# Layer 0 expert stage: the three remainders of a pair of blocks are taken by VectorE in place of GpSimd

## The chip, the cores and the metric

The kernel runs on all eight cores of one Trainium2 chip. The cores do not exchange data; each computes what all cores need of layer 0 for itself and at the end its own share of the output rows. The metric is the device time of the slowest core, in microseconds (us); the median of three runs of the kernel before is 2553.35 us (2549.16 to 2553.4).

The engines of a core are named as in the profile: PE (TensorE, with PEld for its weight loads), DVE (VectorE), ACT (ScalarE), POOL (GpSimd) and SP (SyncE, which here only issues DMAs).

## The reference, cut to what matters

The model is a two-layer decoder over 512 tokens of width 1024. What is changed lies in the expert layer (PEER) of layer 0:

```python
PEER_NKEYS = 128; PEER_N = 128 * 128; PEER_HEADS = 8; PEER_TOPK = 16
def block(xb):                                   # xb: 512 tokens x 1024
    ...                                          # ids, gate: the 128 chosen experts of each token
    hid = jnp.einsum('td,ted->te', xb, u_tab[ids], preferred_element_type=jnp.float32)
    act = (gate * jax.nn.gelu(hid, approximate=False)).astype(xb.dtype)
    return jnp.einsum('te,ted->td', act, v_tab[ids])
```

All arithmetic is float32.

## The kernel before, in words

**Two ways to the same sum.** For 384 of the 512 tokens the stage does the expert sum densely: instead of gathering the chosen rows it multiplies with all 16384 experts, in 128 blocks of 128 experts, with gates that are zero where an expert was not chosen. The last 128 tokens are done by gathering: POOL fetches for each of the 128 choices (steps) one row of the u table and one of the v table per token by indirect DMA (128 x 1024 float32 each), and DVE takes a dot product with the u row and adds the weighted v row to the accumulator.

**The dense part.** For the first 64 blocks ("early") the product with u and its GELU were made in an earlier stage and stored in DRAM; for the other 64 ("late") it is made here. The stage `peer_experts` (name prefix `p0e`) runs over 64 pairs, each of one early and one late block. For a pair j, SP loads the late u block (`u`), the stored early GELU (`ge`), two gate blocks (`g`) and two v blocks (`v`). PE runs `hide(j)` (24 matmuls of 384 columns: h times u, L1813) and two `mix` (18 matmuls of 512 columns each: activations times v, L2256, added up in PSUM over the whole stage).

**Remainders.** To keep float32 accuracy every operand goes to PE as a rounded part (type fp32r) and a remainder (raw minus rounded), in three products: high by high, high by low, low by high. ACT makes the rounded parts (`uTh` L2274, `vh` L2281, `acth` L2286 and L2290). The remainders of the activations (`actl`, L2379 and L2384, 128 x 384) are taken by DVE. The remainders of u (`uTl`, L2322, 128 x 1024, once a pair) and of v (`vl`, L2326, 128 x 1024, twice a pair) are taken by POOL: `low_u` and `low_v`.

**What sets the order.** Each engine runs a list written by hand, and semaphores tie the lists. PE: `mix(2j)`, `hide(j+1)`, `mix(2j+1)`. `hide(j)` waits for `low_u(j)`, `mix(m)` for `low_v(m)` and for the activation's remainder. ACT: splits, rounded activations and `gelu` (L2297, one a pair). DVE: the gate products (`weigh_late`, `weigh_early`, L2357), the activations' remainders, two dot products (L1837; only in the first 46 pairs), a small weight product (L2401, 128 x 2), two weighted adds (L1862). POOL: two u-row fetches (L1830, first 46 pairs), `low_v`, two v-row fetches (L1854), `low_v`, `low_u`. SP loads into rings of 2 `u`, 3 `v`, 4 `g` and 3 `ge` buffers; a load waits until the remainder (or the gate product) of the block that had the buffer is done. The rounded and the remainder buffers of v are three deep (`VS`), of u two.

The following functions are the ones that the change touches, with their callers.

Of the kernel before, what the change touches and what calls it, by code (L numbers as in the profile page):

```python
# [10 lines left out]
ALU = mybir.AluOpType  # L11
# [1786 lines left out]
PAIRS = NKEYS // 2  # L1798
# [360 lines left out]
def peer_experts(nc, c, name, hTh, hTl, acc, x_last, ids, gate, hid_last, weight, u_tab, uT_tab, v_tab, gates, early):  # L2159
# [3 lines left out]
    VS = 3  # L2163
    RAW_U, RAW_V, RAW_G, RAW_E = 2, 3, 4, 3
    with Stage(nc, name) as s:
        u_rows = [s.sb(f"u_rows{i}", [P, D]) for i in range(4)]
        u = [s.sb(f"u{i}", [P, KC, P]) for i in range(RAW_U)]
        uTh = [s.sb(f"uTh{i}", [P, KC, P], F32R) for i in range(2)]
        uTl = [s.sb(f"uTl{i}", [P, KC, P], F32R) for i in range(2)]
# [35 lines left out]
        with s.block() as block:  # L2205
# [61 lines left out]
            @block.scalar  # L2267
            def _(act):
                def split_u(j):
                    act.wait_ge(load_u[j % RAW_U], 16 * (j // RAW_U + 1))  # L2270

                    if j >= 2:
                        act.wait_ge(hid, j - 1)
                    nc.scalar.copy(rows(uTh[j % 2][:]), rows(u[j % RAW_U][:])).then_inc(u_high, 1)  # L2274

                def split_v(m):
                    act.wait_ge(load_v[m % RAW_V], 16 * (m // RAW_V + 1))

                    if m >= VS:
                        act.wait_ge(summed, m - VS + 1)  # L2280
                    nc.scalar.copy(vh[m % VS][:], v[m % RAW_V][:]).then_inc(v_high, 1)  # L2281

                def high_early(j):

                    act.wait_ge(early_gated, j + 1)
                    nc.scalar.copy(act_h[2 * j % 4][:], ge[j % RAW_E][:]).then_inc(early_high, 1)  # L2286

                def high_late(j):
                    act.wait_ge(late_gated, j + 1)
                    nc.scalar.copy(act_h[(2 * j + 1) % 4][:], gel[j % 2][:]).then_inc(late_high, 1)  # L2290

                def gelu(j):

                    act.wait_ge(hid, j + 1)
                    if j >= 2:
                        act.wait_ge(late_low, j - 1)
                    nc.scalar.activation(gel[j % 2][:], hps[j % 2][:], ACT.Gelu).then_inc(gelued, 1)  # L2297

                split_u(0)
                split_v(0)  # L2300
                high_early(0)
                split_v(1)
                split_u(1)
                gelu(0)
                for j in range(PAIRS):
                    split_v(2 * j + 2) if j + 1 < PAIRS else None
                    high_late(j)
                    if j + 1 < PAIRS:
                        high_early(j + 1)
                        gelu(j + 1)  # L2310
                        split_v(2 * j + 3)
                    if j + 2 < PAIRS:
                        split_u(j + 2)
                    if j < DOT_PAIRS:
                        act.wait_ge(dots.dotted, (j + 1) * PER_PAIR)
                        nc.scalar.activation(weight[:, part(j)], hid_last[:, part(j)], ACT.Gelu).then_inc(last_gelued, 1)

            @block.gpsimd
            def _(pool):
                def low_u(j):  # L2320
                    pool.wait_ge(u_high, j + 1)
                    nc.gpsimd.tensor_tensor(rows(uTl[j % 2][:]), rows(u[j % RAW_U][:]), f32(rows(uTh[j % 2][:])), ALU.subtract).then_inc(u_low, 1)  # L2322

                def low_v(m):
                    pool.wait_ge(v_high, m + 1)
                    nc.gpsimd.tensor_tensor(vl[m % VS][:], v[m % RAW_V][:], f32(vh[m % VS][:]), ALU.subtract).then_inc(v_low, 1)  # L2326

                def fetch_u(j):
                    for i in range(j * PER_PAIR, (j + 1) * PER_PAIR):
                        dots.fetch(pool, i)  # L2330

                def fetch_v(j):
                    for i in range(j * PER_PAIR, (j + 1) * PER_PAIR):
                        mixes.fetch(pool, i)

                fetch_u(0)
                fetch_v(0)
                low_u(0)
                low_v(0)
                low_v(1)  # L2340
                low_u(1)
                fetch_v(1)
                for j in range(PAIRS):
                    if j + 1 < DOT_PAIRS:
                        fetch_u(j + 1)
                    if j + 1 < PAIRS:
                        low_v(2 * j + 2)
                    if j + 2 < PAIRS:
                        fetch_v(j + 2)
                    if j + 1 < PAIRS:  # L2350
                        low_v(2 * j + 3)
                    if j + 2 < PAIRS:
                        low_u(j + 2)

            @block.vector
            def _(dve):
                mult = lambda out, g_m: nc.vector.tensor_tensor(out, out, flat(g_m), ALU.mult)  # L2357

                def weigh_early(j):
                    m = 2 * j  # L2360
                    dve.wait_ge(load_e[j % RAW_E], 16 * (j // RAW_E + 1))
                    dve.wait_ge(load_g[m % RAW_G], 16 * (m // RAW_G + 1))

                    if m >= 4:
                        dve.wait_ge(summed, m - 3)
                    mult(ge[j % RAW_E][:], g[m % RAW_G][:]).then_inc(early_gated, 1)
# [9 lines left out]
                def low_early(j):  # L2376
                    dve.wait_ge(early_high, j + 1)
                    a = 2 * j % 4
                    nc.vector.tensor_tensor(act_l[a][:], ge[j % RAW_E][:], f32(act_h[a][:]), ALU.subtract).then_inc(early_low, 1)  # L2379

                def low_late(j):
                    dve.wait_ge(late_high, j + 1)
                    a = (2 * j + 1) % 4
                    nc.vector.tensor_tensor(act_l[a][:], gel[j % 2][:], f32(act_h[a][:]), ALU.subtract).then_inc(late_low, 1)  # L2384

                weigh_early(0)
                low_early(0)
                for j in range(PAIRS):
                    weigh_late(j)
                    if j + 1 < PAIRS:  # L2390
                        weigh_early(j + 1)
                    low_late(j)
                    if j + 1 < PAIRS:
                        low_early(j + 1)
                    if j < DOT_PAIRS:
                        for i in range(j * PER_PAIR, (j + 1) * PER_PAIR):
                            dots.dot(dve, i)

                    if 1 <= j <= DOT_PAIRS:
                        dve.wait_ge(last_gelued, j)  # L2400
                        nc.vector.tensor_tensor(weight[:, part(j - 1)], weight[:, part(j - 1)], gate[:, part(j - 1)], ALU.mult).then_inc(last_weighed, 1)  # L2401
                        dve.wait_ge(last_weighed, j)
                    for i in range(j * PER_PAIR, (j + 1) * PER_PAIR):
                        mixes.mix(dve, i)
# [82 lines left out]
```

## Time and profile before

| what | value |
|---|---|
| median of three runs | 2553.35 us |
| profiled execution: span of the slowest core (5) | 2551.1 us |
| what the median has beside that span | 2553.35 - 2551.1 = 2.25 us |
| PE busy | 2112.0 us (83%) |
| DVE busy | 1759.4 us (69%) |
| POOL busy | 1364.3 us (53%) |
| ACT busy | 751.3 us (29%) |
| spans of the eight cores | 2526.0 to 2551.1 us |

The stage of the change fills about 1235 us to 2125 us of the span. In the page's row of 40 slices (one is 63.8 us) it is slices 20 to 33: first 46 pairs with the gathered dot products, then 18 without. "PEclk" and "clock" are the clock that TensorE was granted, as a share of 2.4 GHz. The page does not give the profiled execution's own device time apart from the span. An "idle before" of an engine with its releaser says what that engine waited for; DMA share is the mean busy share of the core's 16 DMA engines.

### The profile page before, as it was taken

The page shows a single profiled execution, that of the slowest core. Times are in us where ns is not written, and L with a number is a line of the kernel's source. Part 1 is how long each engine was busy: PE and PEld are TensorE (multiplying, and loading weights), DVE is VectorE, ACT ScalarE, POOL GpSimd, SP SyncE. Part 2 cuts the span into 40 slices and gives each one's busy share as a digit, 9 for nine tenths or more (in the row PEclk, how much of TensorE's full clock was granted, in tenths as well). Part 3 has the DMA queues.
Part 4 walks back from the last instruction along what each step waited for, and adds up shares of the span by engine and source line. Part 5 has one row for each costly group of instructions (what it writes and reads, how often), then busy time and mean ns, then how long its engine had stood idle before and what let it go on. Part 6 is the DMA issues. An engine that isn't in the chain of part 4 may idle for free. (4 is left out here: it accounts for less than half of the span.)

```text
span 2551.1 us, 29167 instructions; the slowest of 8 cores (2526.0 to 2551.1 us)
## 1 busy us (share of the span) xinstructions
PE 2112.0 (83%) x10899; PEld 1771.6 (69%) x10899; DVE 1759.4 (69%) x2852; ACT 751.3 (29%) x1281; POOL 1364.3 (53%) x740
## 2 busy tenths in 40 slices
PE   6998788876998889666398889888989994986685
PEld 5885688875888888655377777777778884556332
DVE  3532655525896477899399999999997555337864
ACT  2223233322223333344133333333323332320100
POOL 3340100032346776776499999999997772001350
PEclk8999999988999999999699999999999997985798
DMA  4320000023235766234999999999988774428896
GB/s 117 99 83 1 2 1 1 1 83 99 70 124 178 227 199 196 82 132 149 300 311 301 304 304 299 303 299 309 295 295 267 263 255 122 154 66 280 285 337 237
DMA packets 200875, 473.89 MB, mean 186 GB/s; under 512 B 16512, under 2 KB 122464, under 8 KB 191904
## 3 DMA queue, kind: packets, MB, share of 16 engines
q1 hardware_dynamic: 144720, 231.37, 29.2%
q0 software_dynamic: 46224, 201.87, 23.3%
q10 hardware_dynamic: 9792, 38.80, 4.2%
q8 instruction: 87, 1.43, 0.2%
q14 instruction: 52, 0.43, 0.1%
HBM read 431.88 MB, written 40.11 MB: 185 GB/s over the span
## 5 line engine op out<-in xcount | busy, mean ns | idle before, releaser
L2326 POOL TENSOR_TENSOR p0e_vl<-p0e_v,p0e_vh 128x1024 fp32r<-128x1024 f32 x128 | 327.7, 2560 | 52.7 <-ACT p0e_vh L2281 50.9
L1813 PE MATMUL p0e_hps<-p0h_hTh,p0e_uTh 128*128 128x384 f32 x512 | 178.0, 348 | 106.8 <-POOL p0e_uTl L2322 106.8
L2357 DVE TENSOR_TENSOR p0e_ge<-p0e_ge,p0e_g 128x384 f32<-128x384 f32 x64 | 217.0, 3390 | 36.1 <-DMA p0e_g<-gates 36.1
L2256 PE MATMUL p0e_ops<-p0e_vh,p0e_acth 128*128 128x512 f32 x768 | 237.7, 390 | 1.4 <-DVE p0e_actl L2379 1.3
L2256 PE MATMUL p0e_ops<-p0e_vl,p0e_acth 128*128 128x512 f32 x768 | 237.1, 390 | 0.0
L2256 PE MATMUL p0e_ops<-p0e_vh,p0e_actl 128*128 128x512 f32 x768 | 237.1, 390 | 0.0
L1930 POOL TENSOR_TENSOR p0s_low<-p0s_raw,p0s_high 128x1024 fp32r<-128x1024 f32 x64 | 177.5, 2775 | 109.5 <-ACT p0s_high L2002 109.2
L1813 PE MATMUL p0s_qps<-p0h_hTh,p0s_high 128*128 128x384 f32 x512 | 181.8, 355 | 37.8 <-POOL p0s_low L1930 37.8
L1813 PEld LDWEIGHTS p0e_hps<-p0h_hTh,p0e_uTh 128*128 128x128 f32 x512 | 97.3, 190 | 127.1 <-POOL p0e_uTl L2322 126.4
L1862 DVE SCALAR_TENSOR_TENSOR trunk_h<-p0e_v_rows,p0h_weight,trunk_h 128x1024 f32<-128x1024 f32 x128 | 171.4, 1339 | 9.1 <-DVE trunk_h L1862 0.5
L1813 PE MATMUL p0s_qps<-p0h_hTl,p0s_high 128*128 128x384 f32 x512 | 176.6, 345 | 0.0
L1813 PE MATMUL p0s_qps<-p0h_hTh,p0s_low 128*128 128x384 f32 x512 | 176.3, 344 | 0.0
L1854 POOL DMA_INDIRECT p0e_v_rows<-in_v_dram,p0h_ids x128 | 160.2, 1251 | 27.1 <-issue 21.9
L1813 PE MATMUL p0e_hps<-p0h_hTl,p0e_uTh 128*128 128x384 f32 x512 | 172.7, 337 | 0.0
L1813 PE MATMUL p0e_hps<-p0h_hTh,p0e_uTl 128*128 128x384 f32 x512 | 172.7, 337 | 0.0
L2281 ACT CAST p0e_vh<-p0e_v 128x1024 fp32r<-128x1024 f32 x128 | 134.5, 1051 | 121.0 <-PE p0e_ops L2256 96.9
L2256 PEld LDWEIGHTS p0e_ops<-p0e_vl,p0e_acth 128*128 128x128 f32 x768 | 144.1, 188 | 31.1
L2256 PEld LDWEIGHTS p0e_ops<-p0e_vh,p0e_actl 128*128 128x128 f32 x768 | 144.1, 188 | 30.7
L1830 POOL DMA_INDIRECT p0e_u_rows<-in_u_dram,p0h_ids x92 | 138.9, 1509 | 48.7 <-POOLq L72 29.2
L2256 PEld LDWEIGHTS p0e_ops<-p0e_vh,p0e_acth 128*128 128x128 f32 x768 | 143.1, 188 | 27.7 <-POOL p0e_vl L2326 1.6
L2322 POOL TENSOR_TENSOR p0e_uTl<-p0e_u,p0e_uTh 128x1024 fp32r<-128x1024 f32 x64 | 159.1, 2486 | 0.5 <-ACT p0e_uTh L2274 0.5
L2124 PE MATMUL p0g_bank<-p0g_first,p0g_second 128*128 128x128 f32 x768 | 111.6, 291 | 53.9 <-POOL p0g_first L2106 46.3
(515 smaller groups left out, 5133.2 us busy)
## 6 DMA issues: line engine op xcount, KB each, us to landing
p0e_v<-in_v_dram SPq DMA_DIRECT2D x128, 512.0 KB
p0s_raw<-in_uT_dram SPq DMA_DIRECT2D x64, 512.0 KB
p0e_u<-in_uT_dram SPq DMA_DIRECT2D x64, 512.0 KB
p0e_g<-gates SPq DMA_DIRECT2D x128, 192.0 KB
gdnp_raw<-in_a_w_in_dram SPq DMA_DIRECT2D x16, 1024.0 KB
early<-p0s_gel ACTq DMA_DIRECT2D x64, 192.0 KB
p0e_ge<-early SPq DMA_DIRECT2D x64, 192.0 KB
p0s_raw<-in_peer_w_q_dram SPq DMA_DIRECT2D x8, 1024.0 KB
```

The lines of the kernel that those rows point to most:

```text
L1813: return self.nc.tensor.matmul(out, w[:, k, :], x[:, k, 0:DENSE], start=(i == 0), stop=(i == self.steps - 1))
L1830: self.nc.gpsimd.indirect_dma_start(self.rows[i % self.ring][:], None, self.u_tab, bass.IndirectOffsetOnAxis(ap=self.ids[:, at:at + 1], ax ...
L1854: self.nc.gpsimd.indirect_dma_start(self.rows[i % self.RING][:], None, self.v_tab, bass.IndirectOffsetOnAxis(ap=self.ids[:, i:i + 1], axis ...
L1862: self.nc.vector.scalar_tensor_tensor(self.acc, self.rows[i % self.RING][:], self.weight[:, i:i + 1], self.acc, ALU.mult, ALU.add).then_in ...
L1930: nc.gpsimd.tensor_tensor(uTl[n % 2], u[n % RAWS].rearrange("p (k n) -> p k n", n=P), uTh[n % 2].bitcast(F32), ALU.subtract).then_inc(u_lo ...
L2124: last = nc.tensor.matmul(bank[b][:, m, :], second[r][:, m, :], first[r][:, m, :], start=True, stop=True)
L2256: last = nc.tensor.matmul(ops[t][half][:], lhsT[m % 4][:, at], rhs[m % VS][:, half * BANK:(half + 1) * BANK], start=(m == 0 and n == 0), s ...
L2281: nc.scalar.copy(vh[m % VS][:], v[m % RAW_V][:]).then_inc(v_high, 1)
L2322: nc.gpsimd.tensor_tensor(rows(uTl[j % 2][:]), rows(u[j % RAW_U][:]), f32(rows(uTh[j % 2][:])), ALU.subtract).then_inc(u_low, 1)
L2326: nc.gpsimd.tensor_tensor(vl[m % VS][:], v[m % RAW_V][:], f32(vh[m % VS][:]), ALU.subtract).then_inc(v_low, 1)
L2357: mult = lambda out, g_m: nc.vector.tensor_tensor(out, out, flat(g_m), ALU.mult)
```

## The change

All three remainders of u and v in the stage move from POOL's list into DVE's, with the same operands, the same waits and the same semaphores. POOL keeps only the row fetches. On DVE, `low_v(2j+2)` stands behind the gate products, `low_v(2j+3)` behind the activations' remainders and `low_u(j+2)` behind that, ahead of the dot products. On ACT, the rounding of the second v block (`split_v(2j+3)`) is put ahead of `gelu(j+1)`.

```diff
--- before.py
+++ after.py
@@ -2307,8 +2307,8 @@
                     high_late(j)
                     if j + 1 < PAIRS:
                         high_early(j + 1)
+                        split_v(2 * j + 3)
                         gelu(j + 1)
-                        split_v(2 * j + 3)
                     if j + 2 < PAIRS:
                         split_u(j + 2)
                     if j < DOT_PAIRS:
@@ -2317,14 +2317,6 @@
 
             @block.gpsimd
             def _(pool):
-                def low_u(j):
-                    pool.wait_ge(u_high, j + 1)
-                    nc.gpsimd.tensor_tensor(rows(uTl[j % 2][:]), rows(u[j % RAW_U][:]), f32(rows(uTh[j % 2][:])), ALU.subtract).then_inc(u_low, 1)
-
-                def low_v(m):
-                    pool.wait_ge(v_high, m + 1)
-                    nc.gpsimd.tensor_tensor(vl[m % VS][:], v[m % RAW_V][:], f32(vh[m % VS][:]), ALU.subtract).then_inc(v_low, 1)
-
                 def fetch_u(j):
                     for i in range(j * PER_PAIR, (j + 1) * PER_PAIR):
                         dots.fetch(pool, i)
@@ -2335,22 +2327,12 @@
 
                 fetch_u(0)
                 fetch_v(0)
-                low_u(0)
-                low_v(0)
-                low_v(1)
-                low_u(1)
                 fetch_v(1)
                 for j in range(PAIRS):
                     if j + 1 < DOT_PAIRS:
                         fetch_u(j + 1)
-                    if j + 1 < PAIRS:
-                        low_v(2 * j + 2)
                     if j + 2 < PAIRS:
                         fetch_v(j + 2)
-                    if j + 1 < PAIRS:
-                        low_v(2 * j + 3)
-                    if j + 2 < PAIRS:
-                        low_u(j + 2)
 
             @block.vector
             def _(dve):
@@ -2383,15 +2365,31 @@
                     a = (2 * j + 1) % 4
                     nc.vector.tensor_tensor(act_l[a][:], gel[j % 2][:], f32(act_h[a][:]), ALU.subtract).then_inc(late_low, 1)
 
+                def low_u(j):
+                    dve.wait_ge(u_high, j + 1)
+                    nc.vector.tensor_tensor(rows(uTl[j % 2][:]), rows(u[j % RAW_U][:]), f32(rows(uTh[j % 2][:])), ALU.subtract).then_inc(u_low, 1)
+
+                def low_v(m):
+                    dve.wait_ge(v_high, m + 1)
+                    nc.vector.tensor_tensor(vl[m % VS][:], v[m % RAW_V][:], f32(vh[m % VS][:]), ALU.subtract).then_inc(v_low, 1)
+
+                low_u(0)
                 weigh_early(0)
+                low_v(0)
                 low_early(0)
+                low_v(1)
+                low_u(1)
                 for j in range(PAIRS):
                     weigh_late(j)
                     if j + 1 < PAIRS:
                         weigh_early(j + 1)
+                        low_v(2 * j + 2)
                     low_late(j)
                     if j + 1 < PAIRS:
                         low_early(j + 1)
+                        low_v(2 * j + 3)
+                    if j + 2 < PAIRS:
+                        low_u(j + 2)
                     if j < DOT_PAIRS:
                         for i in range(j * PER_PAIR, (j + 1) * PER_PAIR):
                             dots.dot(dve, i)
```

How one pair stands in DVE's list, with dot products. `p0e_ge` and `p0e_gel` are early and late GELU, `p0e_g` gates, `p0e_actl`, `p0e_vl` and `p0e_uTl` remainders, `trunk_h` the accumulator. Before:

```order
L2357 TENSOR_TENSOR p0e_gel<-p0e_gel,p0e_g 128x384
L2357 TENSOR_TENSOR p0e_ge<-p0e_ge,p0e_g 128x384
L2384 TENSOR_TENSOR p0e_actl<-p0e_gel,p0e_acth 128x384
L2379 TENSOR_TENSOR p0e_actl<-p0e_ge,p0e_acth 128x384
L1837 SCALAR_TENSOR_TENSOR p0e_u_rows,p0h_hid_last<-p0e_u_rows,p0h_x_last 128x1024 x2
L2401 TENSOR_TENSOR p0h_weight<-p0h_weight,p0h_gate 128x2
L1862 SCALAR_TENSOR_TENSOR trunk_h<-p0e_v_rows,p0h_weight,trunk_h 128x1024 x2
```

DVE's list for one pair, after the change:

```order
L2339 TENSOR_TENSOR p0e_gel<-p0e_gel,p0e_g 128x384
L2339 TENSOR_TENSOR p0e_ge<-p0e_ge,p0e_g 128x384
L2374 TENSOR_TENSOR p0e_vl<-p0e_v,p0e_vh 128x1024
L2366 TENSOR_TENSOR p0e_actl<-p0e_gel,p0e_acth 128x384
L2361 TENSOR_TENSOR p0e_actl<-p0e_ge,p0e_acth 128x384
L2374 TENSOR_TENSOR p0e_vl<-p0e_v,p0e_vh 128x1024
L2370 TENSOR_TENSOR p0e_uTl<-p0e_u,p0e_uTh 128x1024
L1837 SCALAR_TENSOR_TENSOR p0e_u_rows,p0h_hid_last<-p0e_u_rows,p0h_x_last 128x1024 x2
L2399 TENSOR_TENSOR p0h_weight<-p0h_weight,p0h_gate 128x2
L1862 SCALAR_TENSOR_TENSOR trunk_h<-p0e_v_rows,p0h_weight,trunk_h 128x1024 x2
```

Three subtractions of 128 x 1024 have come in, all ahead of the pair's gathered work; nothing else has changed its place.

POOL's list from the start of the stage, before (from the second `L1830` row on, one pair):

```order
L1830 DMA p0e_u_rows<-in_u_dram,p0h_ids 128x1024 x2
L1854 DMA p0e_v_rows<-in_v_dram,p0h_ids 128x1024 x2
L2322 TENSOR_TENSOR p0e_uTl<-p0e_u,p0e_uTh 128x1024
L2326 TENSOR_TENSOR p0e_vl<-p0e_v,p0e_vh 128x1024 x2
L2322 TENSOR_TENSOR p0e_uTl<-p0e_u,p0e_uTh 128x1024
L1854 DMA p0e_v_rows<-in_v_dram,p0h_ids 128x1024 x2
L1830 DMA p0e_u_rows<-in_u_dram,p0h_ids 128x1024 x2
L2326 TENSOR_TENSOR p0e_vl<-p0e_v,p0e_vh 128x1024
L1854 DMA p0e_v_rows<-in_v_dram,p0h_ids 128x1024 x2
L2326 TENSOR_TENSOR p0e_vl<-p0e_v,p0e_vh 128x1024
L2322 TENSOR_TENSOR p0e_uTl<-p0e_u,p0e_uTh 128x1024
```

And from the same place after the change:

```order
L1830 DMA p0e_u_rows<-in_u_dram,p0h_ids 128x1024 x2
L1854 DMA p0e_v_rows<-in_v_dram,p0h_ids 128x1024 x4
L1830 DMA p0e_u_rows<-in_u_dram,p0h_ids 128x1024 x2
L1854 DMA p0e_v_rows<-in_v_dram,p0h_ids 128x1024 x2
L1830 DMA p0e_u_rows<-in_u_dram,p0h_ids 128x1024 x2
```

POOL's three subtractions of each pair are gone, and only its fetches are left. PE's list is the same in both kernels.

## Rows read from the trace of the kernel before

**Rows 1.** Cores: span and mean granted TensorE clock of two of the eight.
```profile
core 2: 2549.2 us, clock 0.919
core 5: 2551.1 us, clock 0.934
```

**Rows 2.** Windows, core 5: length; PE, PEld, DVE, ACT, POOL busy; clock; DMA share; GB/s.
```profile
1400.00:1500.00 100.00, 88.42 (x420) 75.90 (x420) 98.14 (x78) 31.48 (x49) 93.79 (x50) 1.00 0.94 303
2000.00:2100.00 100.00, 100.00 (x487) 88.44 (x486) 58.48 (x49) 34.08 (x48) 76.53 (x41) 1.00 0.76 262
1300.00:1900.00 600.00, 533.57 (x2536) 457.95 (x2535) 588.91 (x463) 189.52 (x295) 562.80 (x296) 1.00 0.94 303
```

**Rows 3.** Waits, core 5, 1400 to 1500 us: total us, times, longest.
```profile
PEld p0e_hps L1813 <- POOL p0e_uTl L2322: 13.6, 7, 2.2
PE p0e_hps L1813 <- POOL p0e_uTl L2322: 10.6, 7, 1.8
```

**Rows 4.** Timeline, core 5: start us, us, engine, line, operation, idle before and releaser.
```profile
1410.20 5.59 DVE L2357 TENSOR_TENSOR p0e_ge<-p0e_ge,p0e_g 128x384 f32<-128x384 f32 x1
...
1410.64 2.42 POOL L2326 TENSOR_TENSOR p0e_vl<-p0e_v,p0e_vh 128x1024 fp32r<-128x1024 f32 x1
...
1412.99 2.38 POOL L2322 TENSOR_TENSOR p0e_uTl<-p0e_u,p0e_uTh 128x1024 fp32r<-128x1024 f32 x1
...
1415.42 0.19 PEld L1813 LDWEIGHTS p0e_hps<-p0h_hTh,p0e_uTh 128*128 128x128 f32 x1 [2.17 <-POOL p0e_uTl L2322]
```

**Rows 5.** Timeline of ACT, core 5, late part: two GELUs in a row.
```profile
2001.72 0.49 ACT L2297 ACTIVATE p0e_gel<-p0e_hps 128x384 f32<-128x384 f32 x1 [6.33 <-PE p0e_hps L1813]
...
2014.11 0.49 ACT L2297 ACTIVATE p0e_gel<-p0e_hps 128x384 f32<-128x384 f32 x1 [6.33 <-PE p0e_hps L1813]
```

**Rows 6.** DVE and ACT operations by tile or line, core 5: ns min/median/max, first and last start.
```profile
L802 DVE TENSOR_TENSOR trunk_h<-trunk_h,ln_gain x4: 1211/1218/1226, 2138.4 to 2147.1; 128x1024 f32<-128x1024 f32 x4
...
L2357 DVE TENSOR_TENSOR p0e_gel<-p0e_gel,p0e_g x64: 546/558/2768, 1255.9 to 2113.7; 128x384 f32<-128x384 f32 x64
...
L2401 DVE TENSOR_TENSOR p0h_weight<-p0h_weight,p0h_gate x46: 154/2355/2361, 1278.1 to 1915.0; 128x2 f32<-128x2 f32 x46
...
L1862 DVE SCALAR_TENSOR_TENSOR trunk_h<-p0e_v_rows,p0h_weight,trunk_h x128: 1270/1285/3393, 1262.9 to 2119.2; 128x1024 f32<-128x1024 f32 x128
...
L1837 DVE SCALAR_TENSOR_TENSOR p0e_u_rows<-p0e_u_rows,p0h_x_last x92: 1212/1219/1225, 1260.6 to 1902.7; 128x1024 f32<-128x1024 f32 x92
...
L2281 ACT CAST p0e_vh<-p0e_v x128: 1041/1052/1062, 1246.1 to 2113.6; 128x1024 fp32r<-128x1024 f32 x128
```

**Rows 7.** POOL's row fetches by tile, core 5, the same columns.
```profile
L1854 POOL DMA_INDIRECT p0e_v_rows<-in_v_dram,p0h_ids x128: 933/1093/2017, 1237.8 to 2098.9; - x128
...
L1830 POOL DMA_INDIRECT p0e_u_rows<-in_u_dram,p0h_ids x92: 937/1094/2000, 1235.3 to 1884.9; - x92
```

**Rows 8.** GELU line L2297 in short windows: core 5 twice, then core 2 three times.
```profile
L2297 ACT ACTIVATE p0e_gel<-p0e_hps x2: 493/493/493, 1320.9 to 1335.3; 128x384 f32<-128x384 f32 x2
...
L2297 ACT ACTIVATE p0e_gel<-p0e_hps x3: 492/492/492, 1902.3 to 1927.4; 128x384 f32<-128x384 f32 x3
...
L2297 ACT ACTIVATE p0e_gel<-p0e_hps x2: 492/492/492, 1321.5 to 1335.3; 128x384 f32<-128x384 f32 x2
...
L2297 ACT ACTIVATE p0e_gel<-p0e_hps x1: 493/493/493, 1895.1 to 1895.1; 128x384 f32<-128x384 f32 x1
...
L2297 ACT ACTIVATE p0e_gel<-p0e_hps x10: 490/492/493, 1447.6 to 1575.3; 128x384 f32<-128x384 f32 x10
```

**Rows 9.** Windows with full DMA queues: core 0 and core 4 early, core 5 late.
```profile
1255.00:1265.00 10.00, 8.99 (x37) 7.83 (x38) 8.14 (x10) 4.34 (x6) 8.69 (x6) 0.83 1.00 342
...
1255.00:1265.00 10.00, 9.60 (x48) 8.34 (x47) 9.78 (x11) 4.45 (x7) 8.92 (x6) 1.00 0.95 298
...
2445.00:2485.00 40.00, 28.83 (x62) 11.77 (x61) 19.72 (x40) 1.43 (x7) 17.65 (x16) 0.96 0.99 344
```

**Rows 10.** Windows, core 2: a stretch at a lower granted clock.
```profile
1440.00:1580.00 140.00, 140.00 (x593) 123.79 (x592) 137.38 (x112) 43.76 (x69) 130.49 (x70) 0.81 0.97 304
```

## The prediction

> **What bounds the kernel now.** I first read the cores. All eight end within 25 us of each other, core 5 last and core 2 next, 1.9 us behind it [rows 1]; a gain must come on both. Then the windows. In the part of the stage with gathered dot products, POOL is busy 93.79 of 100 us and DVE 98.14, while PE at full clock is busy 88.42; in the part without them PE is busy without a break [rows 2]. So the first part has another bound than PE. The waits name it: PE's weight load and matmul for `hide` wait for POOL's `uTl`, 7 times in 100 us, which is once a pair, up to 2.2 us each [rows 3]. The timeline shows why POOL is late: it takes the second `vl` and then `uTl`, 2.42 and 2.38 us, and PE starts the moment the second ends [rows 4].
>
> The same rows show where DVE's 98% comes from. Its gate product of 128 x 384 takes 0.55 us undisturbed [rows 6], but 5.59 us here: it ends when POOL's two subtractions are over [rows 4]. The 128 x 2 product takes 0.15 us at best and 2.36 in the median [rows 6]. DVE's busy time is mostly standing behind POOL, so it isn't full.
>
> The period of a pair comes from GELU, one a pair. Between the stage's 6th and 47th, core 5 takes (1902.3 - 1320.9) / 41 = 14.18 us and core 2 (1895.1 - 1321.5) / 41 = 13.99 us [rows 8]. Without dot products it is 2014.11 - 2001.72 = 12.39 us [rows 5], with PE full [rows 2]: PE's own time for a pair. So 1.6 to 1.8 us a pair is to be had, over 41 pairs; the last 17 pairs have nothing to give.
>
> **The change, part by part.** *POOL* loses its three subtractions, 2.42 + 2.42 + 2.38 = 7.2 us a pair [rows 4]. It keeps four fetches of 0.93 to 2.02 us [rows 7], at most 8.1 us a pair, under 12.39, and nothing else waits in its list. Cost: none, hidden by PE. The fetches run at least a pair ahead of their use, by rings of 4 and 6 rows.
>
> *DVE* gets three subtractions of 128 x 1024. The nearest row is a 128 x 1024 product of two SBUF operands, 1.22 us [rows 6]: 3.66 us a pair. Bounds: 1.21 us, undisturbed, and 2.4 us, if each stood behind something as POOL's own do. I take 1.22, since nothing of POOL's that stretched DVE is left. A pair on DVE is then 4 x 0.55 (gates, activation remainders) + 3.66 + 2 x 1.22 (dots) + 0.15 + 2 x 1.285 (adds) = 11.0 us [rows 6], 1.4 us under 12.39. It isn't the bound, but near.
>
> *The waits.* `low_u(j+2)` on DVE now waits for `split_u`, which ACT runs behind `gelu(j+1)`, so behind the end of `hide(j+1)`. Queued behind it on DVE are dots, adds, the next gate products and the remainder that `mix(2j+3)` needs. From the end of `hide(j+1)`: GELU 0.49 [rows 5], split 1.05, subtraction 1.22, dots 2.44, product 0.15, adds 2.57, gate products 1.10, `vl` 1.22, remainder 0.55 [rows 6], together 10.8 us. PE begins `mix(2j+3)` 12.39 us after that point (`mix(2j+1)`, `mix(2j+2)`, `hide(j+2)` lie between). 1.6 us spare: no new wait of PE, as long as DVE is not delayed more than that. The second v split, now ahead of GELU on ACT, waits for `mix(2j)`, done before `hide(j+1)` even begins: cost none, and PE's `hide` covers it.
>
> *What is late next.* Faster pairs ask more of DMA. Core 5 moves 303 GB/s [rows 2], by its period 303 x 14.18 = 4.30 MB a pair; at 12.39 us that would be 347 GB/s. What can it get? Soon after the stage's start, with loads queued up, eight cores read 298 to 342 GB/s over 10 us (mean of the eight 320; rows 9 have the ends); with large rows and full queues late in the kernel core 5 holds 344 over 40 us [rows 9]. At 320 a pair takes 13.4 us, at 344 12.5. The trace has no stretch of this mix at a higher rate, so these are the bounds, with 12.39 below. I take 13.0 us (331 GB/s), the middle.
>
> A rule would leave DMA out of it. The Trainium skill (HBM Reference, Specifications) puts a core's share at about 358 GB/s when both cores of a pair stream; the estimate by that is 4.30 / 0.358 = 12.0 us, under PE's 12.39. No stretch here shows 358 held, so the rows decide, and it speaks only for the PE-bound rival below.
>
> *Clock.* Core 2 has 140 us at a granted clock of 0.81, with PE busy throughout [rows 10]; it costs nothing now, as the pair takes (1575.3 - 1447.6) / 9 = 14.19 us there [rows 8], close to what POOL asks anyway. That is cover which goes: these 10 pairs stay at 14.2. Core 5's clock is 1.00 for all 600 us [rows 2].
>
> *Start and end.* `low_u(0)` gets shorter by 2.4 - 1.2 = 1.2 us [rows 4, 6], and so does `low_u(1)`; bounds 0 (ACT waits for the v loads then) and 4; I take 2. After the last pair nothing changes.
>
> **The sum**, against the profiled execution. Core 2: 31 pairs x (13.99 - 13.0) = 30.7, and 2 at the start: 2549.2 - 33 = 2516. Core 5: 41 x (14.18 - 13.0) = 48.4 and 2: 2501. The slowest is core 2; the median of the runs stands 2.25 us above the profiled span: **2518 us**.
>
> **The rivals.**
>
> *PE-bound: DMA delivers 347 GB/s.* For it: the 40 us at 344, and DMA's share of 0.94 now, not 1. Against: the mix has small pieces, and the eight cores want it at once. Core 2: 31 x (13.99 - 12.39) + 2 = 51.6, so 2500; without the 0.81 stretch 67.6, so 2484.
>
> *DMA-paced, but no 0.81 stretch on the last core.* 41 x 0.99 + 2 = 42.6: 2509. Twice as long a stretch: 21 x 0.99 + 2 = 23: 2528. The far end of the DMA bound, 13.4 us: 31 x 0.59 + 2 = 20: 2531.
>
> *DMA is full already*: its share is 0.94 at 303 GB/s [rows 2]. The pair stays at 14: no change, 2552. Against: PE and POOL do not wait for a load in rows 3, and [rows 9] show more.
>
> *The lower clock holds wherever PE is full (slower).* If a PE that no longer pauses draws a granted clock of 0.81 for the whole stage, every pair takes 14.19 us [rows 8, 10]: on core 2 41 x 0.2 = 8 us more in the first part and 17 x (14.19 - 12.39) = 31 us more in the last, 2588. It turns into a loss once the whole first part and a single late pair are caught. The Trainium skill (TensorE: Matmul & The Clock Gate, Seeing it yourself) states that rule: cores of a die that run dense matmuls together are held at 13/16 of the clock while the load lasts. The trace has the level but not the holding: with PE busy 100 of 100 us the clock is 1.00 [rows 2].
>
> *Fetches hold DVE up (slower).* If each fetch kept DVE waiting for its 1.09 us, a pair would be 11.0 + 4.4 = 15.4 us, 1.4 more than now: about 2609. Against: of the 92 dot products none took over 1.225 us [rows 6], though 92 u and as many v fetches were issued over the same stretch.
>
> **How the numbers follow.** Forecast (DMA-paced around 13.0 with a 0.81 stretch) 0.44; PE-bound 0.24; DMA-paced without the stretch 0.12; longer stretch or 13.4 and beyond 0.05; DMA full already 0.06; lower clock throughout 0.07; fetches hold DVE 0.02. What can be told from no change is about 0.2%, 5 us. Faster: 0.44 + 0.24 + 0.12 + 0.05 = 0.85; same 0.06; slower 0.09. Range 2482 to 2537: from PE-bound without a low clock to a little over the 13.4 us case; left out are no change and both slower cases, with a little below.
>
> **What would show it right or wrong.** In the changed profile: DVE's gate products at 0.55 us throughout; its subtractions at 1.22; DVE busy near 85% in the first part; PE waiting for `uTl` no more. The period by GELU tells the cases apart: 12.4 is PE-bound, 12.7 to 13.4 with waits of ACT for the loads of `u` and `v` is DMA, 14.2 with a clock of 0.81 the clock. DMA over 320 GB/s must show. The forecast is wrong if PE waits for a DVE remainder once a pair, if the fetches grow past 3 us, or if the period stays at 14 at full clock.

## The result, and the profile after

The changed kernel takes 2531.24 us (median of 15 runs) beside 2554.7 us for the kernel before (15 runs). The ratio of the undisturbed executions is 0.9899, with a 95% interval of 0.9879 to 0.992: 1.0% faster, some 26 us. In the experiments medians are sometimes raised by executions in which one die ran at a lower clock, so kernels are compared by that ratio and by their profiles.

Spans of the cores after (core 5 was last before, in [rows 1]; now it is core 6), and behind them core 6 of the kernel before:

```profile
core 2: 2515.2 us, clock 0.931
core 5: 2527.7 us, clock 0.928
core 6: 2530.6 us, clock 0.927
...
core 6: 2543.7 us, clock 0.919
```

First the GELU line, one instruction a pair. The first row is core 5 of the kernel before, all 64 pairs:

```profile
L2297 ACT ACTIVATE p0e_gel<-p0e_hps x64: 485/493/493, 1255.3 to 2113.2; 128x384 f32<-128x384 f32 x64
```

Core 5 after, all pairs, and then the 6th to the 47th:

```profile
L2297 ACT ACTIVATE p0e_gel<-p0e_hps x64: 480/492/493, 1265.0 to 2084.9; 128x384 f32<-128x384 f32 x64
...
L2297 ACT ACTIVATE p0e_gel<-p0e_hps x42: 480/488/493, 1324.5 to 1874.3; 128x384 f32<-128x384 f32 x42
```

The 41 periods of the dot part take 549.8 us, 13.41 a pair, where [rows 8] gave 14.18: 0.77 x 41 = 31.6 us won. The first GELU comes 9.7 us later, the 6th 3.6 us later. From the 47th to the last it is 210.6 us (before 210.9), and the rest of the kernel took 4.9 us more on this core (442.8 instead of 437.9; over the cores it lies between 430 and 443 before and between 435 and 443 after). 31.6 - 3.6 + 0.3 - 4.9 = 23.4 us, the 2551.1 - 2527.7 of core 5.

Core 6, which now sets the time, won only 13.1 us. The first row is the kernel before, the second the changed one:

```profile
L2297 ACT ACTIVATE p0e_gel<-p0e_hps x42: 491/492/494, 1325.0 to 1900.1; 128x384 f32<-128x384 f32 x42
...
L2297 ACT ACTIVATE p0e_gel<-p0e_hps x42: 479/487/493, 1327.1 to 1878.4; 128x384 f32<-128x384 f32 x42
```

It won 23.8 us in the dot part, but its 6th GELU came 2.1 us later, and behind the 47th it lost 8.6 us. Of these, 6.7 us lie behind the stage, in a part that takes 429 to 443 us over the cores and profiles of both kernels, so they are not put down to the change. Over all eight cores the mean period falls from 14.03 to 13.42 us, 25 us in 41 pairs, and the mean span from 2542.1 to 2520.7.

The windows of core 5 after, to be held against [rows 2] (columns as there):

```profile
1300.00:1850.00 550.00, 521.16 (x2468) 454.31 (x2467) 425.50 (x574) 187.86 (x288) 221.25 (x164) 0.98 0.97 317
1900.00:2000.00 100.00, 100.00 (x485) 88.28 (x485) 63.90 (x73) 36.65 (x49) 29.86 (x16) 1.00 0.79 261
```

PE is busy 95% in the dot part (before 89%), DVE has fallen from 98 to 77% although it got three subtractions a pair, and DMA's share is 0.97 at 317 GB/s. 317 x 13.41 = 4.25 MB a pair. The same product over 1300 to 1850 us before is 302 x 14.18 = 4.28: the bytes are the same, and the prediction's 4.30 was a little high.

DVE's and POOL's operations, core 5 (ns min/median/max); the first row is the kernel before, the others are after:

```profile
L2357 DVE TENSOR_TENSOR p0e_ge<-p0e_ge,p0e_g x64: 546/2727/7928, 1243.2 to 2101.8; 128x384 f32<-128x384 f32 x64
...
L2339 DVE TENSOR_TENSOR p0e_ge<-p0e_ge,p0e_g x64: 549/553/560, 1248.4 to 2078.2; 128x384 f32<-128x384 f32 x64
...
L2374 DVE TENSOR_TENSOR p0e_vl<-p0e_v,p0e_vh x128: 1215/1224/1228, 1253.5 to 2081.9; 128x1024 fp32r<-128x1024 f32 x128
...
L2370 DVE TENSOR_TENSOR p0e_uTl<-p0e_u,p0e_uTh x64: 1218/1225/1227, 1244.7 to 2074.0; 128x1024 fp32r<-128x1024 f32 x64
...
L2399 DVE TENSOR_TENSOR p0h_weight<-p0h_weight,p0h_gate x46: 154/157/164, 1292.2 to 1889.3; 128x2 f32<-128x2 f32 x46
...
L1854 POOL DMA_INDIRECT p0e_v_rows<-in_v_dram,p0h_ids x128: 933/1136/1947, 1241.0 to 2066.5; - x128
```

No DVE operation of this core is stretched any more: the gate product never takes over 0.56 us (up to 7.9 before), the 128 x 2 product 0.16. The two gate products and the 128 x 2 product together took 8.3 us a pair before and take 1.3 now: 7.0 us of standing went and 3.7 us of subtractions came. Who waits now, core 5, 1300 to 1850 us (total us, times, longest):

```profile
POOL p0e_u_rows L1830 <- DVE p0e_u_rows L1837: 293.1, 41, 14.9
...
ACT p0e_vh L2281 <- DMA p0e_v<-in_v_dram: 117.6, 49, 7.2
...
DVE p0e_vl L2374 <- ACT p0e_vh L2281: 52.7, 37, 6.9
...
PEld p0e_ops L2256 <- DVE p0e_vl L2374: 33.8, 17, 3.6
...
PE p0e_ops L2256 <- DVE p0e_actl L2366: 28.8, 17, 3.3
```

Read from the row of PEld upwards: PE waits for a v remainder, DVE for the rounding, ACT for the load of v. The remainder is only the last hand in a chain that begins with DMA. The last row has the same origin: on DVE the activation's remainder now stands behind a v remainder, so a late load of v holds that up too. POOL's 293 us are an engine that has run ahead and waits for a free buffer; they cost nothing.

### The profile page after: what moved, and what is told of

The parts are those of the page before. It is cut to its first block and busy times, and to the rows that moved or that the text cites. A ratio compares the mean times of both kernels' runs of the same rounds, so it can differ in the third digit from the quotient of the medians.

```text
span 2530.6 us, 29167 instructions; the slowest of 8 cores (2508.7 to 2530.6 us)
## 1 busy us (share of the span) xinstructions
PE 2117.1 (84%) x10899; PEld 1782.2 (70%) x10899; DVE 1612.8 (64%) x3044; ACT 758.0 (30%) x1281; POOL 896.2 (35%) x548
## 3 DMA queue, kind: packets, MB, share of 16 engines
q0 software_dynamic: 46224, 201.87, 24.6%
## 5 line engine op out<-in xcount | busy, mean ns | idle before, releaser
L2256 PE MATMUL p0e_ops<-p0e_vh,p0e_acth 128*128 128x512 f32 x768 | 244.2, 400 | 32.7 <-DVE p0e_actl L2366 28.1
L1830 POOL DMA_INDIRECT p0e_u_rows<-in_u_dram,p0h_ids x92 | 125.8, 1367 | 372.6 <-DVE p0e_u_rows L1837 328.9
L1854 POOL DMA_INDIRECT p0e_v_rows<-in_v_dram,p0h_ids x128 | 183.6, 1434 | 180.1 <-DVE trunk_h L1862 145.4
L2374 DVE TENSOR_TENSOR p0e_vl<-p0e_v,p0e_vh 128x1024 fp32r<-128x1024 f32 x128 | 156.4, 1222 | 94.8 <-ACT p0e_vh L2281 94.7
L2370 DVE TENSOR_TENSOR p0e_uTl<-p0e_u,p0e_uTh 128x1024 fp32r<-128x1024 f32 x64 | 78.4, 1225 | 150.5 <-ACT p0e_uTh L2274 150.0
L1862 DVE SCALAR_TENSOR_TENSOR trunk_h<-p0e_v_rows,p0h_weight,trunk_h 128x1024 f32<-128x1024 f32 x128 | 164.4, 1284 | 8.8
L2124 PEld LDWEIGHTS p0g_bank<-p0g_first,p0g_second 128*128 128x128 f32 x768 | 94.5, 194 | 71.3 <-POOL p0g_first L2106 58.8
L1813 PEld LDWEIGHTS p0s_qps<-p0h_hTh,p0s_high 128*128 128x128 f32 x512 | 98.3, 192 | 56.3 <-POOL p0s_low L1930 55.8
## 6 DMA issues: line engine op xcount, KB each, us to landing
p0e_v<-in_v_dram SPq DMA_DIRECT2D x128, 512.0 KB, 12.6
p0e_ge<-early SPq DMA_DIRECT2D x64, 192.0 KB, 12.6
```

The costliest lines, as they stand in the source:

```text
L1813: return self.nc.tensor.matmul(out, w[:, k, :], x[:, k, 0:DENSE], start=(i == 0), stop=(i == self.steps - 1))
L1830: self.nc.gpsimd.indirect_dma_start(self.rows[i % self.ring][:], None, self.u_tab, bass.IndirectOffsetOnAxis(ap=self.ids[:, at:at + 1], ax ...
L1854: self.nc.gpsimd.indirect_dma_start(self.rows[i % self.RING][:], None, self.v_tab, bass.IndirectOffsetOnAxis(ap=self.ids[:, i:i + 1], axis ...
L1862: self.nc.vector.scalar_tensor_tensor(self.acc, self.rows[i % self.RING][:], self.weight[:, i:i + 1], self.acc, ALU.mult, ALU.add).then_in ...
L2124: last = nc.tensor.matmul(bank[b][:, m, :], second[r][:, m, :], first[r][:, m, :], start=True, stop=True)
L2256: last = nc.tensor.matmul(ops[t][half][:], lhsT[m % 4][:, at], rhs[m % VS][:, half * BANK:(half + 1) * BANK], start=(m == 0 and n == 0), s ...
```

## The experiments

Theory A: in the dot part, now that POOL's list is out of the way, bytes over the rate at which all eight cores can read (some 318 GB/s each for this mix) set the pair. Theory B: the rings give a load too little lead. Theory C: DVE's longer list or the order delays the pair.

**Half of each v load**, edit of the changed kernel:

```diff
-                    sp.dma_start(v[m % RAW_V][:], v_v[block_of(m)]).then_inc(load_v[m % RAW_V], 16)
+                    cols = D if m < RAW_V else D // 2
+                    sp.dma_start(v[m % RAW_V][:, 0:cols], v_v[block_of(m)][:, 0:cols]).then_inc(load_v[m % RAW_V], 16)
```

> The changed kernel, but after the first three v blocks of the expert stage each v load brings only the first 512 of 1024 columns (the rest of the buffer is old data; the output is therefore not the reference's). Same number of DMAs, same work on every engine, 0.52 MB of 4.3 MB a pair less. Theory A (the eight cores together draw no more than about 320 GB/s each): a pair needs 3.7 MB / 320 = 11.7 us, under PE's 12.39, so the dot part runs at 12.4 to 12.6 a pair instead of 13.45 and the kernel comes to about 2490 to 2500 us. Theory B (rings too short for the time a load takes): also faster, less sure, 2495 to 2515. Theory C (DVE's longer list, or the order of the lists, delays the pair): no change, 2531.

Measured: ratio 0.9764 (0.9677 to 0.9851), profiled at 2479.1 us of span. Core 5, the 42 GELUs of the dot part and the window:

```profile
L2298 ACT ACTIVATE p0e_gel<-p0e_hps x42: 492/492/492, 1306.4 to 1814.3; 128x384 f32<-128x384 f32 x42
...
1300.00:1850.00 550.00, 550.00 (x2667) 486.12 (x2666) 454.63 (x615) 200.84 (x310) 248.08 (x171) 1.00 0.92 295
```

507.9 / 41 = 12.39 us a pair, the same on all eight cores, PE busy 550 of 550 us, with DVE's list unchanged. Theory C falls, and with it every doubt about the 11 us list: it fits under PE.

**A fourth raw v buffer**: `RAW_V` 3 to 4 in the changed kernel.

```diff
-    RAW_U, RAW_V, RAW_G, RAW_E = 2, 3, 4, 3
+    RAW_U, RAW_V, RAW_G, RAW_E = 2, 4, 4, 3
```

> The changed kernel with four instead of three raw v buffers (RAW_V 4), so that each v load is issued half a pair period (6 us) earlier. Theory A (bandwidth): the pair's mean stays at 13.3 to 13.5, only smoother; 2525 to 2532 us. Theory B (too little lead for a load that takes 12.6 us from issue to landing): ACT's waits for v go and the pair comes to 12.4 to 12.7; 2490 to 2505 us. Theory C: no change.

Measured: ratio 0.9925 (0.9885 to 0.9965), the changed kernel's own within the interval. Core 5, GELUs of the dot part:

```profile
L2297 ACT ACTIVATE p0e_gel<-p0e_hps x42: 477/484/493, 1323.5 to 1875.8; 128x384 f32<-128x384 f32 x42
```

552.3 / 41 = 13.47. The time is that of theory A, but the run is a weak test of theory B, as the edit gave little lead. SP's waits on core 5, 1300 to 1850 us, first in the changed kernel, then here (L2219 loads gates, L2223 loads v):

```profile
SPq L2219 <- DVE p0e_gel L2339: 187.6, 39, 9.0
SPq L2223 <- DVE p0e_vl L2374: 71.5, 45, 4.2
...
SPq L2219 <- DVE p0e_gel L2339: 157.2, 38, 8.4
SPq L2223 <- DVE p0e_vl L2374: 32.7, 17, 3.7
```

SP works through its list in order, and a load of v stands behind a load of gates, which waits for DVE's gate product. So the fourth buffer shortened mainly the smaller of two waits: from the issue of a v load to its rounding it is now 17.2 to 18.0 us (medians of the eight cores) where it was 16.1 to 17.0, 1 us more and not the 6 that I had expected. What decides on theory B is the next run.

**Seven eighths of each v load**, the same edit as the first with `D * 7 // 8`.

> The changed kernel, with v loads of 896 of the 1024 columns after the first three blocks (output not the reference's): 0.13 MB of 4.26 MB a pair less. If bytes over a fixed rate set the pair in the dot part, its mean falls in proportion, 13.4 x 4.13 / 4.26 = 13.0 us, and the kernel by 41 x 0.4 = 16 us, to about 2515. If the number of DMAs or their lead decided (the half-load run cut those waits too), a loss of 3% of the bytes would leave the pair at 13.4 and the time at 2531.

Measured: ratio 0.9848 (0.9811 to 0.9885), median 2518.75; its own companion, the changed kernel again on that chip (expected and measured next), 0.9894. Core 6, the slowest here (the eight means run from 12.82 to 13.28 us):

```profile
L2298 ACT ACTIVATE p0e_gel<-p0e_hps x42: 479/486/493, 1324.4 to 1866.9; 128x384 f32<-128x384 f32 x42
```

542.5 / 41 = 13.23; the mean over the cores is 13.07 where 13.0 was worked out. With 3% of the bytes gone, the same number of DMAs and the same rings, the pair falls by 2.6% (2.3% against the repeat). Theory B, a lead too short whatever the bytes, does not give that. The kernels' intervals overlap (this one up to 0.9885, the repeat from 0.9856), so it is mainly the periods that carry this, though all five executions of this one (2517 to 2524) lie below all six of the repeat (2529 and more).

> The changed kernel itself, unedited, beside the two others on one chip. Every theory: 0.99 of the kernel before, the dot part at 13.3 to 13.5 us a pair.

Measured: 2530.72, ratio 0.9894 (0.9856 to 0.9932), periods 13.2 to 13.6.

**The half load in the kernel before**, the counterpart.

> The kernel before, but after the first three v blocks each v load brings only half the columns (output not the reference's): 0.52 MB a pair less, as in the same edit of the changed kernel, which there took the pair from 13.4 to 12.39 us. If the kernel before was bound by POOL's list and not by DMA, the pair stays at 13.8 to 14.4 us (mean 14.0) and the time at 2545 to 2555 us. If DMA already had a share in the 14.0, the pair falls towards 13 and the time to 2515 to 2535.

Measured: ratio 0.9999 (0.9957 to 1.004). Core 5, GELUs and window:

```profile
L2298 ACT ACTIVATE p0e_gel<-p0e_hps x42: 492/492/493, 1320.2 to 1895.8; 128x384 f32<-128x384 f32 x42
...
1300.00:1850.00 550.00, 494.11 (x2348) 424.16 (x2348) 539.61 (x432) 177.09 (x274) 515.67 (x275) 1.00 0.89 268
```

575.6 / 41 = 14.04 us with 12% of the bytes gone; the mean of the eight cores is 14.03 with and without these bytes. DMA had no part in the bound of the kernel before, at a share of 0.94 or not, and PE's wait is still the one of [rows 3], once a pair:

```profile
PEld p0e_hps L1813 <- POOL p0e_uTl L2323: 72.8, 40, 2.2
```

The same edit that is worth nothing here is worth 1.0 us a pair after the change: the change has moved the bound from POOL to DMA.

**Only the u remainder on DVE**, both v remainders stay on POOL:

```diff
 DVE:
-                        low_v(2 * j + 2)
-                        low_v(2 * j + 3)
 POOL:
+                    if j + 1 < PAIRS:
+                        low_v(2 * j + 2)
                     if j + 2 < PAIRS:
                         fetch_v(j + 2)
+                    if j + 1 < PAIRS:
+                        low_v(2 * j + 3)
```

> Only the u remainder moves to DVE (with ACT's new order); both v remainders stay on POOL. POOL's list is then 2 x 2.5 + 4 x 1.5 + gaps = 11.8 us, DVE's 8.6 us plus what it stands behind POOL. Theory A (after POOL's list is short enough, DMA at 320 GB/s sets the pair): 13.3 to 13.6 us as with all three moved, 2525 to 2535 us. Rival (DVE's standing behind POOL's two subtractions, up to 2 x 2.2 us a pair, still reaches PE): 13.8 or more, 2540 to 2552 us.

Measured: ratio 0.9948 (0.9909 to 0.9986), about half the gain. Core 1, GELUs of the dot part, and two neighbours in the timeline (start, us):

```profile
L2297 ACT ACTIVATE p0e_gel<-p0e_hps x42: 477/485/487, 1310.4 to 1870.8; 128x384 f32<-128x384 f32 x42
...
1406.35 2.40 POOL L2322 TENSOR_TENSOR p0e_vl<-p0e_v,p0e_vh 128x1024 fp32r<-128x1024 f32 x1
...
1407.25 2.60 DVE L2380 TENSOR_TENSOR p0e_uTl<-p0e_u,p0e_uTh 128x1024 fp32r<-128x1024 f32 x1 [1.72 <-ACT p0e_uTh L2274]
```

560.4 / 41 = 13.67 us, and 13.7 in nearly every pair on every core, where a DMA-bound pair swings; ACT hardly waits for a load of v any more. I had put POOL's list at 11.8 us and DMA as the bound at 13.3 to 13.6. Wrong: the u remainder on DVE starts 0.9 us into POOL's subtraction and takes 2.60 us instead of 1.22, and behind it stand the dots that free POOL's next fetch buffers (POOL's fetches wait 2.5 us for them once a pair). So a ring through both engines remains while the v remainders stand on POOL. This is read from the timeline; no edit takes the stretched subtraction alone away, and the opposite split, only the v remainders on DVE, was not run. Moving all three ends it: another 0.26 us a pair, from 13.68 to 13.42 in the means of the eight cores.

**ACT's new order alone**, in the kernel before.

```diff
-                        gelu(j + 1)
                         split_v(2 * j + 3)
+                        gelu(j + 1)
```

> The kernel before with only ACT's new order (the second v rounding ahead of GELU). My reading gives it no share: PE waits for POOL's u remainder, which stands behind both v remainders in POOL's list. 2550 to 2556 us. Rival: an earlier second v rounding lets POOL start its second subtraction sooner (in the last 18 pairs POOL waits 1.3 us for each), up to 0.5 us a pair: 2525 to 2540 us.

Measured: ratio 0.9988 (0.9948 to 1.0028); core 1 574.4 / 41 = 14.01 a pair:

```profile
L2297 ACT ACTIVATE p0e_gel<-p0e_hps x42: 492/492/493, 1324.5 to 1898.9; 128x384 f32<-128x384 f32 x42
```

The mean of the eight cores is 14.05, where the kernel before has 14.03: no share in the gain.

**The second pair's row fetches held back**, as POOL's old list did:

```diff
                 fetch_v(0)
+                pool.wait_ge(u_low, 2)
                 fetch_v(1)
```

> The changed kernel, but POOL fetches the second pair's v rows only after DVE has taken the second u remainder, as POOL's own list had it before. In the profile after, the stage's first GELU comes 4 to 9 us later than before on five cores. If the two row fetches (1.05 MB) that now go out at once hold up the first loads, the first GELU comes 3 to 6 us earlier and the kernel gains 2 to 6 us: 2525 to 2529. If the start is set by something else, or the bytes are only moved, no change: 2531.

Measured: ratio 0.9905 (0.9855 to 0.9954), no different from the changed kernel. Core 5, first two GELUs, then the 6th to the 47th:

```profile
L2297 ACT ACTIVATE p0e_gel<-p0e_hps x2: 484/488/492, 1246.7 to 1254.1; 128x384 f32<-128x384 f32 x2
...
L2297 ACT ACTIVATE p0e_gel<-p0e_hps x42: 479/486/493, 1314.1 to 1867.0; 128x384 f32<-128x384 f32 x42
```

These times still hold the moment at which the core comes to the stage, which differs from run to run. Counted from SP's issue of the stage's first u load, the first GELU comes after 20.3 us here (mean of the eight cores) and after 20.1 to 20.8 in five profiles of versions in which POOL still takes v remainders ahead of these fetches, the kernel before among them; with the early fetches it is 24.6 to 26.6 in seven profiles. At the 6th GELU nothing is left of it: 86.4 us here, 85.8 in the changed kernel and 85.8 in the kernel before. The fetches come back a little later as a slower start of the loop (67.4 us from the first to the 6th on core 5, where the changed kernel has 59.5). The lateness of the first GELU is shown to be the two early fetches, and it costs nothing by the 6th.

**The dot products spread out.** If bytes bound the first 46 pairs (13.4 us) and PE the last 18 (12.39 us, 261 GB/s), the gathered u rows should be shared more evenly:

```diff
+        starts = [0]
+        while starts[-1] < dots.count:
+            starts.append(min(dots.count, starts[-1] + (2 if len(starts) % 2 else 1)))
+        DOT_PAIRS = len(starts) - 1
+        steps_of = lambda j: range(starts[j], starts[j + 1])
...
-                    for i in range(j * PER_PAIR, (j + 1) * PER_PAIR):
+                    for i in steps_of(j):
                         dots.fetch(pool, i)
```

> The changed kernel, but the 92 dot products with gathered u rows are spread as 2, 1, 2, 1, ... over 62 pairs instead of two in each of 46. Same bytes and same work in all. Theory A (bandwidth 320 GB/s): a pair then asks for 4.0 MB on average, 12.5 us, all along: 62 x 12.5 + 2 x 12.4 = 800 us for the stage instead of 46 x 13.3 + 18 x 12.4 = 835 (less what the first five pairs run ahead, some 9): 15 to 28 us less, 2503 to 2516. Theory B or C (a fixed lateness per pair that bytes do not set): the slower pair is then paid 62 times instead of 46, up to 16 us more: 2531 to 2547.

Measured: median 2504.73, ratio 0.9801 (0.9741 to 0.9861), inside theory A's range. Core 0, all 64 GELUs, and the window:

```profile
L2301 ACT ACTIVATE p0e_gel<-p0e_hps x64: 477/492/493, 1263.9 to 2060.1; 128x384 f32<-128x384 f32 x64
...
1300.00:1850.00 550.00, 541.36 (x2612) 475.46 (x2611) 423.60 (x561) 199.82 (x303) 244.28 (x152) 1.00 0.97 316
```

796.2 / 63 = 12.64 us a pair over the whole stage. The same core has 13.01 in the changed kernel and 13.51 in the kernel before; the means over the eight cores are 12.55, 13.05 and 13.52. PE is busy 541 of 550 us, and DMA still gives 316 GB/s. That is the sharpest sign for theory A: bytes a pair over the period of the dot part come to the same rate three times, 4.26 MB / 13.42 us in the changed kernel, 4.13 / 13.07 with seven eighths of v and 4.00 / 12.61 here, 316 to 317 GB/s each.

> The spread version of the changed kernel a second time, on the chip of the changed kernel's own repeat, to have the two side by side. Expected 0.980 of the kernel before and 0.990 of the changed kernel, some 25 us less, pairs of 12.5 to 12.7 us over the whole stage.

Measured: 2500.61 us, ratio 0.9771 (0.9739 to 0.9803), beside 0.9894 (0.9856 to 0.9932) of the changed kernel on the same chip: 30 us less by the medians, with intervals apart. It computes the whole reference and is the fastest version found.

**The same spread in the kernel before.**

> The kernel before with the 92 dot products spread over 62 pairs as 2, 1, 2, 1. Here POOL's list sets the pair: with 4 fetches 14.0 us, with 2 it is under PE's 12.39. If a pair with 3 fetches takes 12.6 to 13.0 us, the mean is 13.4 and the stage 62 x 13.4 + 2 x 12.4 = 856 us against 46 x 14.0 + 18 x 12.4 = 867: 5 to 15 us less, 2538 to 2550. If the port and the order, not the fetches, make the 14.0, it is paid 62 times: 2560 to 2575. In both cases it stays well behind the spread version of the changed kernel (2504.7), so the two edits pay only together.

Measured: its fastest execution took 2569.44 us, beside 2552.07 of the kernel before; there is no ratio. Core 1, all 64 GELUs:

```profile
L2301 ACT ACTIVATE p0e_gel<-p0e_hps x64: 483/492/495, 1261.6 to 2102.1; 128x384 f32<-128x384 f32 x64
```

840.5 / 63 = 13.34 us a pair, where core 1 of the kernel before has 13.51: 10.7 us won in the stage. Yet that core ended at 2542.3 and the last of this profile at 2567.6. The cores that ended last (2, 3 and 7) had come to the stage late and had their first GELU 35, 26 and 28 us later than in the kernel before, and core 1 had it 13 us later; that lies ahead of the edit. So its stage behaves as expected (a mean of 13.3 us, still with POOL busy 519 of 550 us on core 1), and what it is worth in time is not settled by these runs. That the two edits pay only together isn't shown by a time; the periods show 13.3 with the remainders in POOL's list and 12.6 with them in DVE's.

## Why the prediction was right, and where it missed

- *The bound before* (PE waits for POOL's u remainder; DVE's 98% is standing, not work): right. The half load in the kernel before leaves 14.04 us, and DVE fell to 77% with more to do. "Mostly" standing was too much: it was 7.0 of 13.9 busy us a pair, half.
- *POOL's fetches hidden*: right, the v rows' 0.93 to 1.95 us each, bounds 0.93 to 2.02. *DVE's subtraction 1.22 us*: 1.224 and 1.225. *Its list of 11.0 us under PE's 12.39*: right in kind, shown by the half load, 12.39 with PE never idle. The list is 10.4 us (77% of 13.41) and the 85% busy did not come, as neighbouring DVE operations overlap: dots of 1.22 us start 1.14 us apart.
- *What is late next: DMA*: right in kind; the term of the sum was mis-sized. I took the middle, 331 GB/s and 13.0 us, between a queue-full reading of this very mix (320) and a late one with larger rows (344). The cores read 314 to 321 GB/s (core 5: 317) and the pair takes 13.27 to 13.56. The reading of the same mix was right to 1%, and the other belonged to other traffic. On core 5 that is 0.41 x 41 = 17 us. The case that came is the one that the prediction priced at 13.4 us a pair, and it had put that, together with a longer stretch at the low clock, at 0.05. That its price of 2531 is met to the microsecond is luck, as it counts ten pairs at the low clock that did not come. And the 320 is safe only as a mean of eight cores, as 10 us are short: single cores read up to 387 GB/s over 10 us of the changed stage.
- *Start, -2 us*: it did not come. I counted the shorter subtractions and not that the fetches of the second pair's rows, freed from standing behind them, would go out with the first loads. Core 5's 6th GELU is 3.6 us later. Over all cores it is a scatter from 6.5 us earlier to 9 later, and counted from the stage's first load the means are equal, 85.8 us in both kernels: the term was nothing.
- *A stretch at 0.81 on some core*: not there; in the changed kernel's profile the mean clock over the dot part is 0.98 to 0.99 on all eight cores, where four cores of the kernel before have 0.95.
- *Core 2 at 2516*: it came out at 2515.2, and that is luck. Its pairs took 13.27 us instead of 13.0 (8.4 us more over the 31), the ten pairs of the stretch were not held at 14 (7.2 less), the start gave 1.3 us more and not 2 less (3.3 more), and behind the 47th GELU it won 5.9 us, of which the sum has nothing.
- *The last core*: the kernel's time, 2531, lies 13 us above the forecast of 2518, inside the range. With all cores on the DMA-bound pair it is no longer core 2 that decides but core 6, with core 5 next.
- *The rivals*: PE-bound is not the dot part as a whole, only single pairs of it (18 of the 41 on core 5 take 12.6 us or less, the others more), and the half-load run throughout. The Trainium skill's share of about 358 GB/s when both cores of a pair stream (HBM Reference, Specifications) was not held in this stage: over 550 us no core of the changed kernel read above 321 GB/s, and over 100 us one read 328:

```profile
1500.00:1600.00 100.00, 96.57 (x468) 84.75 (x467) 79.20 (x108) 34.21 (x53) 41.51 (x32) 1.00 0.98 328
```

The slower rivals did not come: after 1900 us PE is busy 100 of 100 us at clock 1.00 again. The Trainium skill's rule that cores of a die which run dense matmuls together are held at 13/16 of the clock (TensorE: Matmul & The Clock Gate, Seeing it yourself) does not agree with this trace; one profile does not refute it. Dot products were not slowed by fetches: at most 1.229 us.

Open: whether the 314 to 321 GB/s are a limit of the memory that cores share or of each core's own DMA engines with these row sizes. The runs changed bytes, not the number of cores that read. Core 0 read 341 GB/s over 40 us of the same stage (1530 to 1570), which speaks rather against a fixed limit of its own engines; it does not exclude one, as the mix of row sizes can differ over so short a stretch.

## What to carry over

An engine that is 98% busy may be standing behind another one: compare an operation's median with its minimum before calling it full. When a bound is taken away, work out what each resource must then deliver, and size it by a stretch with the same traffic and full queues, not by the best number in the trace. And once bytes over time are the bound, look for a neighbouring stretch of the loop that uses less, and move work there: that was worth as much again as the change.

## What the hardware showed that I had not expected

A DMA-bound loop does not run evenly. Of the 41 pairs of core 5, 18 take 12.6 us or less, PE's own time, 16 take up to 14.5, four up to 16, and three 18 to 22. One of these, 1336.9 to 1358.7 us, in ACT's timeline and in the windows:

```profile
1336.86 0.49 ACT L2297 ACTIVATE p0e_gel<-p0e_hps 128x384 f32<-128x384 f32 x1
...
1348.63 1.05 ACT L2281 CAST p0e_vh<-p0e_v 128x1024 fp32r<-128x1024 f32 x1 [5.29 <-DMA p0e_v<-in_v_dram]
...
1357.73 1.05 ACT L2281 CAST p0e_vh<-p0e_v 128x1024 fp32r<-128x1024 f32 x1 [7.23 <-DMA p0e_v<-in_v_dram]
...
1348.00:1352.00 4.00, 1.66 (x8) 1.35 (x8) 2.16 (x3) 1.87 (x3) 0.00 (x0) 0.95 0.96 323
1352.00:1355.00 3.00, 3.00 (x8) 2.31 (x7) 0.00 (x0) 0.00 (x0) 0.00 (x0) 0.50 0.98 306
1352.00:1356.00 4.00, 4.00 (x13) 3.10 (x12) 0.00 (x0) 0.00 (x0) 0.00 (x0) 0.62 0.92 298
```

Two v blocks arrive late in a row, PE stands 2.3 of 4 us, and then its granted clock falls to 1.2 GHz for some 3 us (0.50 from 1352 to 1355), just as its work is there again. So PE pays a late load twice. What the second payment costs the kernel is not shown: the mean clock of core 5's dot part is still 0.98, and DMA goes on reading meanwhile (306 GB/s). In this stage even the issue of a DMA takes long on SP. In the dot part of the kernel before every v load was issued in 0.33 us; now the median on core 5 is 0.83 and the longest 6.5. One of 5.62 us kept the next load, that of gates, waiting until 1346.85. The first row is the kernel before, the others are after:

```profile
L2223 SPq DMA_DIRECT2D p0e_v<-in_v_dram x83: 333/334/334, 1322.5 to 1900.1; - x83
...
L2223 SPq DMA_DIRECT2D p0e_v<-in_v_dram x82: 333/830/6471, 1324.3 to 1873.1; - x82
...
1335.45 0.35 SPq L2223 DMA_DIRECT2D p0e_v<-in_v_dram  x1
...
1341.18 5.62 SPq L2223 DMA_DIRECT2D p0e_v<-in_v_dram  x1
1346.85 1.22 SPq L2219 DMA_DIRECT2D p0e_g<-gates  x1
```
